# Moving the division of the next gate weights within a chunk of the prompt state space

**Trace summary.** How to read it: one execution, slowest core, us unless ns; L and a number is a source line. 1 busy time by engine, 2 the same in 40 slices (tenths; PEclk the granted TensorE clock), 3 DMA queues, 4 the chain that set the end, 5 groups by cost and what they waited for, 6 DMA issues and landing times. The chain is left out here.

```text
span 2126.4 us, 29089 instructions
## 1 busy us (share of the span) xinstructions
PE 1875.1 (88%) x11611; PEld 1655.0 (78%) x11611; DVE 1214.7 (57%) x1278; ACT 815.9 (38%) x1173; POOL 403.1 (19%) x387
## 2 busy tenths in 40 slices
PE   7999999989996999898976998975999999999960
PEld 6899999978886887676745998764788888888850
DVE  4333333326655320576735545327988888888846
ACT  5211111114332331232224222123777777777732
POOL 0000000036441221222230000003722111111003
PEclk9999999999997999999977999986999999999985
DMA  7355555354435966644335434327999999999947
GB/s 233 131 167 171 166 166 172 129 163 118 139 103 149 222 176 159 224 162 143 125 129 179 119 99 135 138 99 281 384 401 411 404 410 402 405 403 406 403 193 267
DMA packets 202471, 472.37 MB, mean 222 GB/s; under 512 B 34581, under 2 KB 160309, under 8 KB 189280
## 3 DMA queue, kind: packets, MB, share of 16 engines
q1 hardware_dynamic: 140416, 321.84, 43.0%
q0 software_dynamic: 16720, 73.60, 10.3%
q10 hardware_dynamic: 45200, 75.06, 9.5%
HBM read 375.53 MB, written 121.93 MB: 234 GB/s over the span
## 5 line engine op out<-in xcount | busy, mean ns | idle before, releaser
L2882 DVE TENSOR_TENSOR k_w_lo<-expert_raw,k_w_hi 128x4096 fp32r<-128x4096 f32 x96 | 424.2, 4421 | 70.9 <-ACT k_w_hi L2826 70.9
L2826 ACT CAST k_w_hi<-expert_raw 128x4096 fp32r<-128x4096 f32 x96 | 348.5, 3632 | 107.4 <-PE k_pu L74 67.6
L72 PE MATMUL a_acc<-a_w_hi,x_hi 128*128 128x256 f32 x648 | 186.7, 288 | 0.3 <-DVE x_lo L231 0.3
L73 PE MATMUL a_acc<-a_w_lo,x_hi 128*128 128x256 f32 x648 | 184.9, 285 | 0.0
L74 PE MATMUL a_acc<-a_w_hi,x_lo 128*128 128x256 f32 x648 | 184.9, 285 | 0.0
L72 PEld LDWEIGHTS a_acc<-a_w_hi,x_hi 128*128 128x128 f32 x648 | 125.9, 194 | 0.7 <-DVE x_lo L231 0.5
L74 PEld LDWEIGHTS a_acc<-a_w_hi,x_lo 128*128 128x128 f32 x648 | 125.9, 194 | 0.0
L73 PEld LDWEIGHTS a_acc<-a_w_lo,x_hi 128*128 128x128 f32 x648 | 125.8, 194 | 0.0
L72 PE MATMUL k_pu<-k_w_hi,k_x_hi 128*128 128x512 f32 x256 | 105.2, 411 | 8.3 <-DVE k_w_lo L2882 8.3
L72 PE MATMUL k_po<-k_w_hi,k_h_hi 128*128 128x512 f32 x256 | 102.6, 401 | 10.6 <-DVE k_h_lo L2903 10.6
L72 PE MATMUL k_pg<-k_w_hi,k_x_hi 128*128 128x512 f32 x256 | 102.2, 399 | 2.6 <-DVE k_x_lo L2887 2.6
(11 more groups left out here) (485 smaller groups left out, 4822.1 us busy)
## 6 DMA issues: line engine op xcount, KB each, us to landing
expert_raw<-in_w_expert_gate SPq DMA_DIRECT2D x32, 2048.0 KB, 10.4
expert_raw<-in_w_expert_up SPq DMA_DIRECT2D x32, 2048.0 KB, 11.9
expert_raw<-in_w_expert_down SPq DMA_DIRECT2D x32, 2048.0 KB, 11.4
m_T<-in_cache_kv_w SPq DMA_DIRECT2D x72, 256.0 KB, 4.2
scratch_o_moe<-k_out ACTq DMA_DIRECT2D x32, 512.0 KB, 11.3
a_w<-in_w_in SPq DMA_DIRECT2D x15, 1024.0 KB, 7.2
scratch_u_tm<-m_T ACTq DMA_DIRECT2D x81, 128.0 KB, 2.2
scratch_o_moe<-e_zeros POOLq DMA_DIRECT2D x8, 1024.0 KB, 5.1
```

The costliest lines, as they stand in the source:

```text
L72: nc.tensor.matmul(out, one_pass(a_hi), one_pass(b_hi), start=(i == 0), stop=False)
L73: nc.tensor.matmul(out, one_pass(a_hi), one_pass(b_lo), start=False, stop=False)
L2826: nc.scalar.copy(one_pass(w_hi[:, kind, :]), raw[:, c % NRAW, :]).then_inc(s_hi, 1)
L2882: nc.vector.tensor_tensor(one_pass(w_lo[:, kind, :]), raw[:, c % NRAW, :], w_hi[:, kind, :], ALU.subtract).then_inc(s_lo, 1)
```

**Timings so far.**

| | before |
|---|---|
| time, median of 3 | 2131.03 us (2129.38 to 2134.65) |
| span of the profiled execution | 2126.4 us |
| TensorE busy | 1875.1 us, 88% |
| VectorE busy | 1214.7 us, 57% |
| ScalarE busy | 815.9 us, 38% |
| GpSimd busy | 403.1 us, 19% |

**Computes.**

```python
u = xn @ w_in
q, k, v, z, xbc, dt_raw, g_a, g_s = jnp.split(u, offs, axis=-1)
...
cb = jnp.einsum("bclgn,bcsgn->bclsg", Cm, Bm)
y_diag = jnp.einsum("bclsg,bclsge,bcsgep->bclgep", cb, decay_ls, xdt)
states = jnp.einsum("bclgn,bclge,bclgep->bcgepn", Bm, decay_end, xdt)
def step(h, inp):
    dec, st = inp
    return h * dec[..., None, None] + st, h
h_final, h_prev = lax.scan(step, h0, (chunk decays, states))
y_off = jnp.einsum("bclgn,bcgepn,bclge->bclgep", Cm, h_prev, jnp.exp(a_cs))
return (y_diag + y_off), h_final
```

**Patch.** VectorE's call that divides gate tile n + 2 moves from between the second and third decay product of chunk n to behind the outputs of the chunk's first group. The same instructions run, with the same waits of their own.

```diff
                     inputs(n)
                     for q in range(NQ):
                         weigh(n, q)
-                        if q == 1:
-                            gates.split(dve, n + 2)
                     state(n, 0)
                     outputs(n, 0)
+                    gates.split(dve, n + 2)
                     state(n, 1)
                     if n + 1 < N:
                         sums(n + 1)
```

**Forecast.** TensorE was taken to set the pace, stopping only for VectorE. Waits of 16.6 us plus slow stretches of 2.3 and 3 us made 22 us, less 1 us for divisions that don't fit: 2110 us predicted, range 2105 to 2118.

**Outcome.** Change in run time: -1.2%.

The kernel with the moved division takes 2102.74 us (median of 4, 2102.31 to 2106.97) against 2130.61 us (median of 4, 2129.38 to 2134.65). The medians differ by 27.9 us. The ratio on record, estimated from the executions and not the quotient of the two medians, is 0.9877 with a 95% interval of 0.9858 to 0.9895, which leaves 22 to 30 us. The prediction of 2110 us with a range down to 2105 us lies above the measured time.

A forecast was written before the change was run, and what follows sets the result against it.

The forecast's parts named there:

- The four waits for the first group's outputs go nearly whole, 16.6 us: TensorE's waits ahead of the second group's state read, in four of eight chunks, were to vanish nearly whole: 16.6 us.
- The outputs pass the division, by 2 us of work and the wait in front: On VectorE, two decay products, the state update and the outputs were to pass 2 us of division and its wait.
- the smaller terms of the sum: Beside the 16.6 us of waits: 2.3 us and 3 us of TensorE's slow stretches, with 1 us taken off.
- A slow stretch behind three of the stops, 2.3 and 3 us: TensorE from state read to next sums: 2.3 us saved behind the 5.94 us stop, about 3 us behind two others together.
- 1 us off for divisions that don't fit: The division, now ahead of VectorE's second state update, mostly fits its 3.09 us wait; 1 us off where it doesn't.
- GpSimd did stretch the first state update, as foreseen: GpSimd's product would sometimes stretch VectorE's state update instead of the division; the update had about a microsecond of slack.
- a cost of the move that measured nothing: Slower case: stretched division delays second update and next sums some 2 us in six chunks, other waits arise: 2143 us; chance 0.01.

**Why the prediction was wrong in its range and right in its mechanism.**

**The cause of the gain.** On VectorE's queue the division of the gate weights, with its waits, stood ahead of the first group's outputs, and TensorE stopped for those outputs in four of eight chunks, for 5.9, 2.5, 3.3 and 4.8 us (16.6 us). With the division behind the outputs all four stops are gone, and with them the slow TensorE products behind three of them, 6.0 us. The phase went from 230.2 to 205.3 us, which is 24.8 of the 25.1 us between the profiled spans; the time went from 2130.61 to 2102.74 us. Moving the division in the first chunk alone shortened the phase by 9.8 us, moving it in all others by 14.4 us.

**"The four waits for the first group's outputs go nearly whole, 16.6 us": right.** The profile after has none of them, and the 9.4 us of TensorE's waits for the weighted inputs are unchanged: no other wait took their place.

**"The outputs pass the division, by 2 us of work and the wait in front": right, and the waits weigh more.** With only the two waits put back at the old place and the division left behind the outputs, TensorE stopped for 8.1 us again and the kernel took 2117.65 us, 10.6 us less than the kernel before beside it; without these waits the gain was 24.8 us (on another chip, beside the kernel before there). (In the second and third chunk the division waited for nothing, and there was no stop to remove.) With the division between the decay products and the state update, 13.6 of 16.6 us of stops stayed, and the time was 2121.22 us against 2128.20 us for the kernel before beside it: it is mainly the outputs that have to pass.

**The step that failed: the smaller terms of the sum.** Beside the 16.6 us the prediction reckoned 5.3 us of slow products, took 1 us off, and came to 21 us in all, so these terms were worth 4.4 us to it. The phase got shorter by 24.8 us, so they were worth 8.2 us: 6.0 us of slow products, nothing off, 1.6 us in the second chunk, which the sum left out, and 0.6 us in small pieces of about 0.15 us in each chunk that had stopped. The next three paragraphs take them in turn.

**"A slow stretch behind three of the stops, 2.3 and 3 us": the right mechanism, sized 0.7 us too small.** From the state read to the next sums it was 6.09, 5.42 and 5.45 us behind the stops of 5.9, 3.3 and 4.8 us, and is 3.64 us in each after the change: 6.0 us in all. That this is the clock was shown by leaving the stops' causes in place and filling them with useless products: TensorE then needed 3.65, 3.74 and 3.75 us, and the kernel got faster, 2123.47 us against 2128.20 us (ratio 0.9975, 0.9959 to 0.9991), with nothing on VectorE moved. The granted clock over these stretches was 0.61 behind the 5.9 us stop and 0.69 behind the other two, and 1.00 with the filler: of its two levels, 1.2 and 2.4 GHz, the lower one stood for most of the stretch. The Trainium skill, "TensorE: Matmul & The Clock Gate", Part 1, states that the array falls to the lower level after idleness and regains the upper one by activity; the trace agrees, with products of 2.02 us behind a stop and 1.12 us with the filler.

**"1 us off for divisions that don't fit": wrong, it cost nothing.** In all six chunks with a division VectorE reached the next sums before TensorE did, and waited 0.65 to 1.42 us for it. The reason given, that the second state update waited 3.09 us for TensorE anyway, was read in the first chunk, where TensorE's slow products lengthened that wait; in the third and fourth chunk it was 1.3 us, less than the 1.9 us of the division. The division fitted there because a second wait, 1.42 us for the next chunk's sums, stood behind it. GpSimd did stretch the first state update, as foreseen, to 2.08 to 2.87 us from 0.69 us in the fourth to sixth chunk; in the fourth TensorE's read began only 0.08 us after VectorE had emptied the accumulators, but no stop came of it. The Trainium skill, "SBUF — State Buffer", Who interferes with whom, states that VectorE and GpSimd share a pair of ports as an exclusive lock; the trace agrees, as each of the three long updates ends about 0.55 us after the GpSimd product of 2.4 us beside it.

**A part left out, which can't be counted as the change's: 1.6 us in the second chunk.** It ran at a full clock in the profile after and at 0.93 in that of before, both with a 2.9 us stop ahead of the state product. A second profile of the changed kernel had 0.87 there and took 26.83 us where the first took 24.09. The phase of the same kernel came out at 205.3 and at 209.1 us.

**The range, and what was chance.** With 24.8 us the time would have been 2105.8 us, just inside the range of 2105 to 2118 us; with the 22.6 us of stops and slow products, 2108. What put it outside is the spread of executions: the four of the kernel before have a median of 2130.61 us, and the profiled one, whose rows the sum used, about 2128.1 us, and that makes 2.5 of the 2.8 us by which the medians differ more than the profiled spans. Over 19 executions on one chip the kernel before took 2122.60 to 2135.86 us, at a mean granted clock of 0.938 to 0.930, and 4 of the changed kernel took 2098.12 to 2106.58 us. Measured once more, on another chip, the change gained 24.8 us by the medians. The range leaned to the slow side, toward a cost of the move that measured nothing, and left 5 us on the fast side for undersized terms and for this spread together.

**What to carry to other kernels.**

On an engine that works in order, a job whose result is needed late should stand behind the jobs on which the bottleneck engine waits, and most of all if it begins with a wait of its own: here the waits cost about 14 us and the work about 11 us. Put it where the engine waits for the bottleneck anyway, and compare its length with the waits that follow it, in a chunk that isn't slowed by the very stop to be removed: here 1.9 us of division against 1.3 and 1.4 us of waiting. A stop of TensorE has a second price in the products behind it, 1.7 to 2.4 us here behind stops of 3.3 to 5.9 us, and it is read as products of double length in the timeline. And when a kernel has many stops near the length at which the clock sometimes falls and sometimes doesn't, the range of a prediction must hold the spread of its executions.

**What the runs showed of the hardware.**

Useless work made the kernel faster: 58 extra products of 512 columns in otherwise idle time took 6.1 us off the phase (230.2 to 224.0 us). In the three chunks with the extra products it was 5.1 us, at no waiting saved; the other 1.0 us was a shorter stop in the fourth chunk.

The same stop doesn't always have the same clock behind it. Seven of the eight profiles have the 2.92 to 2.94 us stop in the second chunk. The stretch from it up to the next read took 8.47 us at a granted clock of 1.00 in the first profile of the change, and as long with the first chunk's division moved alone, but 10.1 us at 0.83 in that of the kernel before, and 11.21 us at 0.74 in the second profile of the change. In the kernel with fillers the products even began at full length and slowed a microsecond later; the rows are those of the gate products behind that stop:

```profile
897.44 1.13 PE L1822 MATMUL e_p_st<-e_xw,e_xb 128*128 128x512 f32 x2 [2.93 <-DVEq L1665]
898.00 0.74 PE L595 MATMUL e_gate_acc<-x_hi,e_gate_w_hi 128*128 128x384 f32 x1
898.58 0.37 PE L596 MATMUL e_gate_acc<-x_lo,e_gate_w_hi 128*128 128x384 f32 x1
898.75 0.52 PE L597 MATMUL e_gate_acc<-x_hi,e_gate_w_lo 128*128 128x384 f32 x1
...
903.51 0.34 PE L596 MATMUL e_gate_acc<-x_lo,e_gate_w_hi 128*128 128x384 f32 x1
```

A product took 0.52 us while the clock was low and 0.34 us after it had risen. The Trainium skill, "TensorE: Matmul & The Clock Gate", Part 1, states that the window of the activity monitor runs free of the kernel, so that the point of a change differs from run to run; the two profiles of one kernel agree with that.
